# Building the gated one-column weights of the expert sum on VectorE instead of ScalarE

## The edit

Where the weights are made.

ScalarE keeps only the Gelu. Its multiplication by the gate and its scaling of the fold go, with the buffer `gw`; VectorE makes `dg` in one instruction with two per-row scalars, `fold2 * ga * gc`. It does so for group k-1 right after the dot product of group k, and for the last group of a tile in `end`. The counts of `gelu_done` are halved. ScalarE no longer reads the gates `gc`, so its waits on `gates_folded` go, those at the start of each tile ahead of the copies of `h2c` (`fold_h2`) among them, and the increments of that semaphore in the first tile go too.

```diff
@@ tail, ScalarE @@
             def begin(e):
                 if some(e):
-                    act.wait_ge(gates_folded, H + e - 1 + P // TS if isinstance(e, int) and e == NB else H + e)
                     fold_h2(e)
             def gelu(e, k):
-                n = NG * e + k
+                act.wait_ge(dot_done, NG * e + k + 1)
                 a = k % RING
-                if not some(e) and k % TOP == 0:
-                    act.wait_ge(gates_folded, k // TOP + 1)
-                act.wait_ge(dot_done, n + 1)
                 act.activation(ga[:, a:a + 1], act8[:, a:a + 1], ACT.Gelu).then_inc(gelu_done, 1)
-                act.wait_ge(gelu_done, 2 * n + 1)
-                act.activation(gw[:, a:a + 1], ga[:, a:a + 1], ACT.Copy, scale=gc[:, k:k + 1]).then_inc(gelu_done, 1)
-                if some(n - DG + 1):
-                    act.wait_ge(v_done, n - DG + 1)
-                act.wait_ge(gelu_done, 2 * n + 2)
-                if isinstance(e, int) and e == NB:
-                    act.activation(dg[:, k % DG, 0:TS], fold[:, :], ACT.Copy, scale=gw[:, a:a + 1])\
-                        .then_inc(diag_done, 1)
-                else:
-                    act.activation(dg[:, k % DG, :], fold2[:, :], ACT.Copy, scale=gw[:, a:a + 1]).then_inc(diag_done, 1)
@@ tail, VectorE @@
-                    if not some(t):
-                        v.sem_inc(gates_folded, 1)
...
+            def diag(e, k):
+                n = NG * e + k
+                folded = isinstance(e, int) and e == NB
+                v.wait_ge(gelu_done, n + 1)
+                if some(n - DG + 1):
+                    v.wait_ge(v_done, n - DG + 1)
+                v.tensor_scalar(dg[:, k % DG, 0:TS] if folded else dg[:, k % DG, :], fold[:, :] if folded else fold2[:, :],
+                                ga[:, k % RING:k % RING + 1], gc[:, k:k + 1], ALU.mult, ALU.mult).then_inc(diag_done, 1)
             def group(e, k):
...
                 v.tensor_tensor_reduce(out=u, in0=u, in1=h2, scale=1.0, scalar=0.0, op0=ALU.mult,
                                        op1=ALU.add, accum_out=act8[:, k % RING:k % RING + 1]).then_inc(dot_done, 1)
+                if k:
+                    diag(e, k - 1)
             def end(e):
                 r = height(e)
+                diag(e, groups_of(e) - 1)
                 v.wait_ge(v_done, NG * e + groups_of(e))
```

More of the change, by code:

```diff
@@ L910, in tail @@
         ga = sb("ga", [P, RING])
-        gw = sb("gw", [P, RING])
         dg = sb("dg", [P, DG, HALF])
@@ L1195, in begin @@
                 if some(e):
-                    act.wait_ge(gates_folded, H + e - 1 + P // TS if isinstance(e, int) and e == NB else H + e)
                     fold_h2(e)
             def gelu(e, k):
-                n = NG * e + k
+                act.wait_ge(dot_done, NG * e + k + 1)
                 a = k % RING
-                if not some(e) and k % TOP == 0:
-                    act.wait_ge(gates_folded, k // TOP + 1)
-                act.wait_ge(dot_done, n + 1)
                 act.activation(ga[:, a:a + 1], act8[:, a:a + 1], ACT.Gelu).then_inc(gelu_done, 1)
-                act.wait_ge(gelu_done, 2 * n + 1)
-                act.activation(gw[:, a:a + 1], ga[:, a:a + 1], ACT.Copy, scale=gc[:, k:k + 1]).then_inc(gelu_done, 1)
-                if some(n - DG + 1):
-                    act.wait_ge(v_done, n - DG + 1)
-                act.wait_ge(gelu_done, 2 * n + 2)
-                if isinstance(e, int) and e == NB:
-                    act.activation(dg[:, k % DG, 0:TS], fold[:, :], ACT.Copy, scale=gw[:, a:a + 1])\
-                        .then_inc(diag_done, 1)
-                else:
-                    act.activation(dg[:, k % DG, :], fold2[:, :], ACT.Copy, scale=gw[:, a:a + 1]).then_inc(diag_done, 1)
[L1217 to L1221, removed]
+            iterate(act, step, gelu, begin, lambda e: None, prologue=lambda: act.wait_ge(conv_in, 32))
         @block.vector
@@ L1449, in begin @@
                         v.tensor_copy(gc[o, 0:NG_S], flat[o, q * NG_S:(q + 1) * NG_S]).then_inc(gates_folded, 1)
-                    v.wait_ge(gates_folded, H + e - 1 + P // TS)
+                    v.wait_ge(gates_folded, e - 1 + P // TS)
                     v.wait_ge(cur_ready, FOLD * e + 1)
@@ L1453, in begin @@
                     v.tensor_copy(gc[:, :], flat).then_inc(gates_folded, 1)
-                    v.wait_ge(gates_folded, H + e)
+                    v.wait_ge(gates_folded, e)
                     v.wait_ge(cur_ready, FOLD * (e + 1))
+            def diag(e, k):
[6 more added lines that the diff above has]
+                                ga[:, k % RING:k % RING + 1], gc[:, k:k + 1], ALU.mult, ALU.mult).then_inc(diag_done, 1)
             def group(e, k):
```

## The program it belongs to

```python
def block(hb):                                  # 128 tokens, hb is 128 x 1024
    q = (hb @ w_query).reshape(128, 8, 2, 128)
    s = einsum('nhpd,hpkd->nhpk', q, sub_keys)  # 8 heads, 2 halves, 128 keys
    s1, i1 = top_k(s[:, :, 0], 16); s2, i2 = top_k(s[:, :, 1], 16)
    cand = s1[..., :, None] + s2[..., None, :]  # 256 pairs per head
    top, sel = top_k(cand, 16); eidx = i1 * 128 + i2 at sel
    g = softmax(top)
    act = gelu(einsum('nd,nhkd->nhk', hb, expert_u[eidx]))
    return einsum('nhk,nhkd->nd', g * act, expert_v[eidx])
```

## Where the time went without the edit

| what | value |
|---|---|
| time, median of 3 (lowest to highest) | 4077.77 us (4065.3 to 4077.89) |
| the profiled execution: its time, its span | 4077.77 us, 4076.0 us |
| busy: TensorE, VectorE, ScalarE, GpSimd | 77%, 63%, 42%, 30% of the span |
| mean granted TensorE clock | 0.883 |
| gathers of experts on the DMA engines | 1056 issues, 1124.27 MB, 68.9% of 16 engines' span |
| VectorE dot product, line 1463 | x1056, mean 1226 ns |
| ScalarE `ga`, line 1205 (Gelu of the dots) | x1056, mean 201 ns |
| ScalarE `gw`, line 1207 (times the gate) | x1056, mean 295 ns |
| ScalarE `dg`, line 1215 (fold, scaled) | x1024, mean 348 ns |
| ScalarE table loads put down to line 1205 | x151, mean 1283 ns |
| ScalarE at line 1190 waited for VectorE line 1453, from 1500 to 4050 us | 43.4 us in 6 waits |

### Its profile

One profiled execution on the slowest core, in us unless ns is written; L12 is line 12 of the kernel. 1 busy time (PEld: TensorE's weight loads), 2 busy tenths in 40 slices (PEclk: granted clock), 3 DMA queues, 4 the chain that ended last, 5 costly groups with the idle time before them and its releaser, 6 DMA issues. The chain is left out here.

```text
span 4076.0 us, 45313 instructions
## 1 busy us (share of the span) xinstructions
PE 3121.7 (77%) x11756; PEld 1462.2 (36%) x11756; DVE 2563.9 (63%) x7129; ACT 1720.8 (42%) x4505; POOL 1211.0 (30%) x1139
## 2 busy tenths in 40 slices
PE   8799979567876887688688858875887588757777
PEld 2466652242242234223332433242334233411331
DVE  0222221468668759766976787678768775956695
ACT  0233320135544544544455445544554554433453
POOL 0000021014323442333244333422442344234333
PEclk9688889678998998899799878987998799879879
DMA  8211131368988999899999999999999899989998
GB/s 317 73 37 37 39 113 80 119 241 351 411 325 302 410 404 365 346 413 403 358 369 412 388 343 370 412 371 341 396 409 374 329 403 407 361 313 417 369 387 362
DMA packets 299722, 1291.74 MB, mean 317 GB/s; under 512 B 39270, under 2 KB 135414, under 8 KB 163124
## 3 DMA queue, kind: packets, MB, share of 16 engines
q0 software_dynamic: 156672, 1124.27, 68.9%
q1 hardware_dynamic: 142780, 164.51, 12.3%
HBM read 1271.34 MB, written 17.79 MB: 316 GB/s over the span
## 5 line engine op out<-in xcount | busy, mean ns | idle before, releaser
L1618 PE MATMUL YY<-ring,dg 128*64 128x512 f32 (+1 forms) x4224 | 1760.3, 682 | 675.0 <-ACT dg L1215 654.0
L1089 POOL DMA_INDIRECT ring<-experts_dram,idxc x1056 | 1160.2, 1099 | 2011.5 <-PE YY L1618 1816.3
L1463 DVE CUSTOM_DVE_ANT_0 ring<-ring,h2c 128x1024 f32<-128x1024 f32 x1056 | 1265.2, 1226 | 518.9 <-DMA ring<-experts_dram,idxc 510.8
L1618 PEld LDWEIGHTS YY<-ring,dg 128*64 128x64 f32 (+1 forms) x4224 | 538.5, 152 | 1744.1 <-ACT dg L1215 1027.4
L1205 ACT ACTIVATE ga<-act 128x1 f32<-128x1 f32 x1056 | 212.1, 201 | 934.8 <-DVE act L1463 932.0
L1215 ACT ACTIVATE dg<-fold,gw 128x64 f32<-128x64 f32 x1024 | 356.1, 348 | 52.1 <-PE YY L1618 3.4
L1207 ACT ACTIVATE gw<-ga,gc 128x1 f32<-128x1 f32 x1056 | 311.1, 295 | 35.1 <-ACT ga L1205 1.0
L1599 PE MATMUL M<-fT,wq 128*128 128x128 f32 (+1 forms) x2304 | 288.0, 286 | 46.0 <-DMA wq<-w_query_dram 46.0
L1599 PEld LDWEIGHTS M<-fT,wq 128*128 128x128 f32 x2304 | 281.1, 203 | 48.9 <-DMA wq<-w_query_dram 47.6
L1240 DVE SCALAR_TENSOR_TENSOR yac<-win,cw,yac 128x128 f32<-128x128 f32 x960 | 262.8, 347 | 0.0
L530 PE MATMUL A<-w_in,hT 128*128 128x512 f32 (+1 forms) x432 | 213.5, 659 | 0.0
(11 more groups left out here) (298 smaller groups left out, 2827.4 us busy)
## 6 DMA issues: line engine op xcount, KB each, us to landing
wq<-w_query_dram SPq DMA_DIRECT2D x72, 1024.0 KB, 16.9
wa<-w_ada_dram SPq DMA_DIRECT2D x12, 2048.0 KB, 8.0
ring<-experts_dram,idxc POOLq DMA_INDIRECT x1056, 12.3
w_in<-w_in_dram SPq DMA_DIRECT2D x1, 10272.0 KB, 33.6
kh<-kT_scratch SPq DMA_DIRECT2D x16, 264.0 KB
xb<-x_prompt_dram SPq DMA_DIRECT2D x8, 512.0 KB, 5.2
t_xb<-x_prompt_dram SPq DMA_DIRECT2D x8, 512.0 KB, 10.9
w_o<-w_o_dram SPq DMA_DIRECT2D x8, 512.0 KB, 5.1
```

What stands on the lines that cost most here:

```text
L1089: pool.indirect_dma_start(ring[:, k % RING, :], None, I["experts"], bass.IndirectOffsetOnAxis(idxc[:, k:k + 1], 0)).then_inc(g_in[k % RING ...
L1463: v.tensor_tensor_reduce(out=u, in0=u, in1=h2, scale=1.0, scalar=0.0, op0=ALU.mult, op1=ALU.add, accum_out=act8[:, k % RING:k % RING + 1]) ...
L1618: mm = pe.matmul(YY[o, half * 512:(half + 1) * 512], dg[:, k % DG, 0:w], ring[:, k % RING, D + half * 512:D + (half + 1) * 512], start=(k ...
```

## On the chip

Run time went up by 2.6%.

The changed kernel takes 4181.28 us (median of 4, 4176.06 to 4193.16) against 4077.83 us (4065.3 to 4080.34): a ratio of 1.0264, 95% interval 1.0233 to 1.0295, so about 105 us slower. The profiled execution has a span of 4173.7 us at a mean granted TensorE clock of 0.871.

The account below looks back on a forecast made before the run. Gathers were taken to bound attention and convolution steps, VectorE the routing. 80 us instruction + 5 us Gelu waits - 40 us at tile changes = +45 us, with slack 37 us slower: 4115 us, between 4062 and 4160 us.

Parts of the forecast that it names:

- which engine sets the pace where: Expert stage: gathers set the pace in attention and convolution steps (407 GB/s), VectorE in the routing (busy 127 of 150 us).
- VectorE sets the pace in the routing, and its new work counts there in full: Routing and catch-up: about 0.2 us for each of about 50 groups a tile, 80 us over 8 tiles.
- Holding a ring buffer until one dot product later should cost nothing, as the DMA queue stays full: Ring buffers of the gathers: releasing each one dot product later was to cost nothing.
- the prediction's case for the other side: Instruction only 0.1 us net, or gathers limiting routing too: tile-change gain and shorter weights path win, about 4050 us; faster 0.23.
- The earlier start behind a change of tile: Change of tile: without the wait for the gates' copy, scores start about 5 us earlier, 40 us saved over 8 tiles.
- Waits for the Gelu, 5 us: VectorE: 5 us added for places where it waits for a Gelu held up behind ScalarE's table loads.
- Taking 0.64 us a group off ScalarE: Expert groups on ScalarE: the 0.64 us removed per group sets the end almost nowhere.

## Looking back

### Why the prediction was wrong

The direction was right, and so was the reading of which engine sets the pace where; the size was not: 37 us slower was forecast, with 82 us as the upper end, and the kernel became about 105 us slower (4077.83 to 4181.28 us, ratio 1.0264). The main cause is two costs of similar size. VectorE's time for the new instruction cost 72 us: that is what a kernel lost in which VectorE does an instruction of the same form and size into a buffer that nobody reads. Weights made one dot product later, still by ScalarE and with no new work on VectorE at all, cost 58 us. Against both stands a small gain of 14 us: ScalarE's copies of `h2c` at a change of tile no longer wait for the gates. Added up, -14 + 72 + 58 = +116 us, close to the 105 us measured, so no third cost of that size is needed. The intervals of the ratios are 5 to 13 us to either side, so the 11 us between the sum and the measured time may be noise, an overlap of the two costs, or a gain from ScalarE's lighter load; no run tells them apart.

1. **VectorE sets the pace in the routing, and its new work counts there in full: right.** The prediction put the instruction at 0.2 us and counted 50 groups in each of 8 tiles, 80 us. The instruction lasts 0.311 us by itself, but its start-to-start step beside the dot products is 0.22 us (dot products every 1.36 us instead of 1.15). That 0.2 us was near is in part luck, as it was taken from the length of another instruction (four of 64x8 in 0.73 us). An instruction of the same size that fed nobody cost 72 us in all; in the routing 8 us a tile, nearly all of the 9 us that 40 groups of 0.22 us make, and in groups 10 to 49, where gathers set the pace, 1 us a tile. In the changed kernel 68 of the 90 us that tiles 1 to 7 lost lie in the routing (867.8 to 935.4 us). Making the weights on ScalarE and at once again from the start of the routing to the end of the tile brought back 89 us; that run takes back both costs there and does not part them.

2. **"Holding a ring buffer until one dot product later should cost nothing, as the DMA queue stays full": wrong, and this is the step that failed.** It cost 58 us. It holds in the attention steps, where one dot product later is 2.9 us on average and gathers take some 15 us from issue to landing: with the late order alone the 40 groups there took 806.1 us in tiles 1 to 7, against 806.5 us without it. But in program order the next dot product can be behind a whole step. In the routing (tiles 2 to 7) the median time from the last dot product of a step to the end of its sum went from 8.2 to 15.6 us; the median of GpSimd's waits of over 5 us for a free buffer, in the routing and just behind it, went from 7.7 to 11.5 us. So the path from dot product to weights, which the prediction's case for the other side took to get shorter, got longer. With the late order alone, making the weights of each step's last group at once brought back 20 of the 58 us; in the changed kernel the same brought back 16 us, with overlapping intervals.

3. **The same step, second half: late weights also delay TensorE's other work.** The remaining 38 us of the 58 are there although no weights are held over a step. With k the last group of a step, TensorE's program has the sum of group k-1 in front of the next step's work and the sum of k behind it, and the weights of k-1 now wait for dot product k, on average 2.9 us away where gathers set the pace. The traces of tiles 1 to 7 fit that. At the start of the routing (groups 79 to 82) VectorE's waits for the scores grew from 53.6 us without late weights to 68.2 us with late weights inside steps only and 63.6 us with the full late order, and the stretch from 182.5 to 195.5 and 192.4 us. Between tiles the waits for the last sum grew from 21.6 to 34.3 and 25.8 us, and the stretch from 83.1 to 96.2 and 89.8 us. The wait for the output projection went from 19.6 to 37.4 us with late weights inside steps only, but just to 21.8 us with the full late order. This reading is argued from the waits; no run separated it from the longer hold of each buffer inside a step.

4. **The earlier start behind a change of tile: right in kind, too large.** 40 us were forecast and 14 us measured. The stretch between tiles shrank by 3.9 us a tile, near the 5 us forecast, but the ring's eight buffers are used up sooner and the catch-up behind it gave 1.4 us a tile back. The other stretches cancel, so the traces of tiles 1 to 7 show 17 us of gain, near the 14 us of the times.

5. **Waits for the Gelu, 5 us: not parted from the rest, and behind something else than table loads.** VectorE shows 107 us of waits for the Gelu, which looks like a cause. But 67 us of it stand at the start of the routing in tiles 1 to 7, where before VectorE had waited 51 us for ScalarE's copy of the scores, and those four groups took 181.6 us against 180.0 us: there the wait mostly changed its name. Inside the routing it is 24 us, where waits for the scores had been 12 us, and 5 us with the extra instruction alone. The 17 waits of over 4 us make up 90 of the 107 us, and all stand in the first steps of a routing. Ahead of each Gelu ScalarE's program has a copy of the queries, and that copy waits for TensorE, as here in the changed kernel:

```profile
2730.90 0.38 ACT L1168 ACTIVATE qh<-M 128x256 f32<-128x256 f32 x1 [6.50 <-PE M L1591]
...
2731.44 0.29 ACT L1200 ACTIVATE ga<-act 128x1 f32<-128x1 f32 x2
2731.68 0.32 DVE L1443 TENSOR_SCALAR dg<-fold,ga,gc 128x64 f32<-128x64 f32 x1 [4.51 <-ACT ga L1200]
```

6. **Taking 0.64 us a group off ScalarE: worth almost nothing, as forecast, as far as the sum shows.** Its busy share fell from 42 to 25% of the span. No run took it off alone; the sum of the other effects leaves some 11 us for it, which is within the intervals.

Without the failed step the measured effects come to 72 - 14 = 58 us, inside the range given; the missing 58 us of the late order carried the result past it. The gain at the changes of tile, put 26 us too high, also made the forecast too low.

### What to carry to other kernels

When work moves to another engine's program, price its place in that program and not only its duration: ask what stands between the producer and the consumer in program order at the longest step, which buffer is held for that long, and what the engine that waits for it has queued behind it. Here that place cost 58 us, nearly as much as the 1056 new instructions did (72 us). A gain found at one point of a pipeline with a ring is to be followed until the ring is full again; the catch-up took a third of it. If an instruction must go to the busy engine, put it only where that engine has slack: the weights on VectorE in the attention and convolution steps, with ScalarE making them in the routing, took 4088 us instead of 4181 us, still not better than before.

### What the runs showed of the hardware

The new VectorE instruction (128x64, two per-row scalars) took 311 ns by itself, and the gap that it opened between two dot products was 0.22 us. Of the 311 ns the 64 columns are about half, as instructions of 128x1 (without per-row scalars) took 0.15 to 0.17 us in the same trace. The Trainium skill, "VectorE: DVE Perf Modes", section "The TRN2 errata — SBUF-src ops pay a fixed extra latency per instruction", says that the extra latency is fixed per instruction and not a factor. The trace agrees in so far as a large fixed part shows; it can't tell the extra from the rest of it.

ScalarE's table loads did not fall when two thirds of its instructions for the experts went: 151 loads at line 1205 before and 151 at line 1200 after, 1283 ns each. The Trainium skill, "ScalarE: Activation LUTs", section "Table sets: the hidden batching unit", has copies as a function that every table set holds, so taking Copy away frees no load; the trace agrees. The change from one table to the other in the routing, in the timeline of ScalarE in the kernel before:

```profile
2709.32 0.19 ACT L1180 ACTIVATION_READ_ACCUMULATOR ge<-top,gs 128x1 f32 x1
2709.52 1.28 ACT L1205 ACT_TABLE_LOAD   x1
2710.82 0.20 ACT L1205 ACTIVATE ga<-act 128x1 f32<-128x1 f32 x1
```

From the end of the last instruction to the start of the next it is 1.31 us.
